# Which engine computes the low parts of the late weights in a decoder block

**Profile.** The page is one execution under the profiler, slowest core; times in us unless marked ns, Lnnn a source line. Parts: engine busy times, 40 slices in busy tenths (PEclk is TensorE's granted clock), DMA queues, the critical chain, the costliest instruction groups (busy, mean ns, idle before and its releaser), DMA issues.

```text
span 791.3 us, 11152 instructions; the slowest of 8 cores (785.7 to 791.3 us)
## 1 busy us (share of the span) xinstructions
PE 765.6 (97%) x4512; PEld 729.0 (92%) x4512; DVE 454.6 (57%) x730; ACT 298.8 (38%) x444; POOL 201.3 (25%) x120
## 2 busy tenths in 40 slices
PE   5899999999999999999999999999999999889997
PEld 5899999999999999999999999988999788668886
DVE  4765353534345363534536352488964558699993
ACT  6742312221131222113122212476524547966660
POOL 1310000010000101000010102656842014478770
PEclk9999999999999999999999999998999999998888
DMA  8326131122113112211311210324432108999970
GB/s 244 123 84 183 54 105 56 54 78 77 60 54 107 54 54 88 73 54 54 107 54 56 98 61 1 113 66 142 135 110 84 38 0 243 308 282 330 330 235 27
DMA packets 26418, 88.52 MB, mean 112 GB/s; under 512 B 2944, under 2 KB 5248, under 8 KB 26368
## 3 DMA queue, kind: packets, MB, share of 16 engines
q1 hardware_dynamic: 26224, 87.46, 35.6%
q10 hardware_dynamic: 144, 0.36, 0.2%
HBM read 87.28 MB, written 0.52 MB: 111 GB/s over the span
## 4 chain that ended last, share of the span: by engine, by line
PE 86%; DVE 7%; ACT 3%; DMA 1%; issue 1%; SPq 1%; POOL 1%; ACTq 0%; DVEq 0%; POOLq 0%
PE ps L1120 28%; PE ps L1122 28%; PE ps L1121 28%; DVE wl L789 2%; DMA h<-in_xT 1%; DVE xl L801 1%; DVE kl L789 1%; DVE xl L789 1%; DVE acc L397 1%; PE ps L1275 1%; DVE h L848 1%; POOL acc L397 1%; ACT xh L500 1%; ACT wh L491 1%; PE ps L1364 0%
## 5 line engine op out<-in xcount | busy, mean ns | idle before, releaser
L1120 PE MATMUL ps<-xh,wh 128*128 128x352 f32 (+1 forms) x832 | 269.5, 324 | 9.4 <-DVE xl L801 9.4
L1121 PE MATMUL ps<-xl,wh 128*128 128x352 f32 (+1 forms) x832 | 268.2, 322 | 0.0
L1122 PE MATMUL ps<-xh,wl 128*128 128x352 f32 (+1 forms) x832 | 268.1, 322 | 0.0
L1120 PEld LDWEIGHTS ps<-xh,wh 128*128 128x128 f32 x832 | 158.6, 191 | 9.7 <-issue 9.3
L1121 PEld LDWEIGHTS ps<-xl,wh 128*128 128x128 f32 x832 | 158.6, 191 | 0.0
L1122 PEld LDWEIGHTS ps<-xh,wl 128*128 128x128 f32 x832 | 158.4, 190 | 0.0
L491 ACT ACTIVATE wh<-wraw 128x1024 fp32r<-128x1024 f32 x110 | 111.2, 1047 | 121.9 <-PE ps L1122 115.5
L449 POOL TENSOR_TENSOR tmp<-tmp,along 128x352 f32<-128x352 f32 x44 | 41.6, 946 | 429.6 <-ACT tmp L561 429.6
L1120 PE MATMUL ps<-kh,wh 128*128 128x352 f32 x352 | 114.0, 324 | 0.1
L1121 PE MATMUL ps<-kl,wh 128*128 128x352 f32 x352 | 113.2, 322 | 0.0
L1122 PE MATMUL ps<-kh,wl 128*128 128x352 f32 x352 | 113.2, 322 | 0.0
(11 more groups left out here) (200 smaller groups left out, 938.9 us busy)
## 6 DMA issues: line engine op xcount, KB each, us to landing
wraw<-in_stream SPq DMA_DIRECT2D x120, 512.0 KB, 4.9
h<-in_stream SPq DMA_DIRECT2D x31, 512.0 KB, 8.3
tmp<-in_stream SPq DMA_DIRECT2D x7, 512.0 KB, 8.6
h<-in_xT SPq DMA_DIRECT2D x8, 352.0 KB, 9.0
wraw<-in_stream SPq DMA_DIRECT2D x4, 256.0 KB, 5.9
out<-hq SPq DMA_DIRECT2D x2, 256.0 KB, 2.2
along<-in_table ACTq DMA_DIRECT2D x1, 352.0 KB, 3.2
consts<-in_smalls SPq DMA_DIRECT2D x1, 81.0 KB, 2.4
```

The costliest lines, as they stand in the source:

```text
L1120: nc.tensor.matmul(o, lhs_hi, rhs_hi, start=start, stop=False)
L1121: nc.tensor.matmul(o, lhs_hi, rhs_lo, start=False, stop=False)
L1122: return nc.tensor.matmul(o, lhs_lo, rhs_hi, start=False, stop=stop)
```

**Starting point.**

| | before |
|---|---|
| time, median of 3 | 793.4 us (790.75 to 872.16) |
| profiled execution, its own time | 793.34 us |
| span of its slowest core (core 6) | 791.3 us |
| spans of cores 0 to 3 | 785.7 to 787.5 us, mean clock 0.993 to 0.998 |
| spans of cores 6 and 7 | 791.3 and 791.1 us, mean clock 0.973 |
| busy on core 6: PE, DVE, ACT, POOL | 765.6, 454.6, 298.8, 201.3 us |

**Task.**

```python
h = h + 0.5 * _swiglu(_rms(h, ffn1_norm[l]), ffn1_w_gate[l], ffn1_w_up[l], ffn1_w_down[l])
u = _rms(h, mix_norm[l]) @ w_in[l]
q, k, v, ca, cg = jnp.split(u, ...)
...   # dilated attention of 8 heads, and a causal convolution of width 31
h = h + jnp.concatenate([attn, conv], axis=-1) @ w_out[l]
h = h + 0.5 * _swiglu(_rms(h, ffn2_norm[l]), ffn2_w_gate[l], ffn2_w_up[l], ffn2_w_down[l])
```

**Modification.** The test that names GpSimd's units is cut to those from the convolution to the first four of the output projection. The low parts of units U_WO + 4 and U_WO + 6, and of the 26 units of the second feed-forward stage that GpSimd had, are computed by VectorE, in its existing loops, which skip a unit only where `lo_by_pool` holds. GpSimd's loop over the second feed-forward stage goes.

```diff
 def lo_by_pool(n):
-    return U_CONV <= n < U_FFN2 and n not in (U_WO + 5, U_WO + 7) or (n >= U_FFN2 and (n - U_FFN2) % 5 in (1, 3))
+    return U_CONV <= n < U_WO + 4
...
                     pool.memset(xl[0:KT * P - KEYS, 4, 0:ATT].bitcast(F32), 0.0).then_inc(v_zero, 1)
-            for n in range(U_FFN2, UNITS):
-                if lo_by_pool(n):
-                    lo_part(n)
```

**Outcome.** The edit saved 0.62% of the run time.

| | before | after |
|---|---|---|
| time, median of 22 | 792.62 us | 790.62 us |
| lowest | 789.93 us | 782.99 us |
| ratio after to before | | 0.9938, 95% interval 0.9911 to 0.9964 |
| profiled execution, its own time | 793.34 us | 790.49 us |
| span of its slowest core | 791.3 us | 788.7 us |

The kernel is 0.6% faster, clear of noise and within 2%. The times after fall into two groups. (The ratio leaves out the other 7: two of 790.08 and 790.18 us, in which all four cores of one die had a mean clock of 0.971 to 0.975, and five of 795.14 to 861.15 us, in which some cores were at 0.960 or lower.)

What follows compares the result with a forecast made beforehand. Transfers were to bound full-clock cores (787.5 to 773 to 779 us, loads 5 us earlier, 10 us lag gone), TensorE those at clock 0.81 (791 to about 787); the slowest core sets the time: 785 us, between 775 and 793.

Steps and rivals of the forecast that it cites:

- VectorE gets faster with more work: Late units: six units were to cost VectorE 8.2 us with all low parts, against 10 to 12 us with roughly three fifths.
- the loads end some 5 us earlier: Late loads: with VectorE faster, the transfer stands next, six units of 0.52 MB at 326 GB/s taking 9.6 us.
- the low parts no longer trail the loads by about 10 us: End of a full-clock core: with this lag gone, it was to go from 787.5 to 773 to 779 us.
- Both terms together: Full-clock core: loads ending some 5 us earlier, and low parts no longer trailing them by about 10 us.
- the 773 us: Lower end of the 773 to 779 us forecast for the end of a core at full clock, from 787.5 us.
- the likelier case: Some core still falls to clock 0.81, where TensorE is saturated: 785 to 790 us; otherwise about 777 us.
- The gain of 3 to 5 us: Core at clock 0.81: only the stretch before 708 us, where VectorE still fed TensorE, gives this back, 791 to about 787.
- The slow side named: Attention tail: 5 added low parts at 1.22 us precede work that releases TensorE, 6 us, giving 799 us.

**Why the time fell by 0.6% and no more.**

The main cause: a VectorE subtraction that starts while GpSimd is subtracting takes 2.4 to 3.4 us, and alone 1.22 us. Taking GpSimd's away makes a core that keeps its clock 7 us faster. But in 14 of the 22 executions after the change the granted clock of some cores falls late in the kernel, mostly of one pair (in the profiled execution to 0.81); TensorE holds those cores, they gain only 2 us, and they set the time. Over the executions with clocks on record (8 before, 22 after), a core with a mean clock of 0.98 or more took a median of 787.1 us before (48 spans) and 779.9 us after (140 spans); a core at 0.965 to 0.98 took 790.2 us before (9) and 788.5 us after (22). Executions without a low-clock core take 783.0 to 785.1 us after, and 790.7 to 793.3 us before; with one pair just below 0.98 they take 790.5 to 791.9 us after, and 792.2 and 793.3 us before.

The single figure of the forecast, 785 us, is close to a gap in the times: no execution took between 785.1 and 790.0 us. The measured median fell into the forecast range because that range, 775 to 793 us, covers both groups; the prediction did call the slower one, at 785 to 790 us, the likelier, but nothing in its rows tells how often the clock falls, so that it came out so is in part luck.

- Forecast: a low part beside GpSimd takes about 3 us, alone 1.22 us; with GpSimd silent VectorE gets faster with more work. Right. After the change every late low part took 1.21 to 1.23 us, and VectorE on core 0 went from 19.76 busy us in 20 to 16.6 to 18.1. With GpSimd set to subtract two idle tiles beside it, nothing else changed, low parts took up to 2.7 us and the kernel 823.67 us. The Trainium skill, SBUF — State Buffer, section "Who interferes with whom", says that a VectorE instruction with two SBUF inputs contends with a GpSimd instruction that reads SBUF, since its second input comes through the read interface the two share. The trace agrees: 2.4 to 3.4 us where VectorE starts beside GpSimd, 1.21 us where it starts alone. What the forecast did not see is that the order counts: a VectorE subtraction that starts up to 1.1 us before GpSimd's keeps its 1.21 us.
- Forecast: VectorE needs 10 to 12 us for a chunk and its transfers 9.6 us, so without the wait for VectorE the loads end some 5 us earlier. Too large. On core 0 before, six chunks from 707.86 to 764.40 us took 9.4 us each, about the pace of the transfers already, whose share was 0.99 to 1.00. The last load of core 0 was issued 5.9 us earlier after the change, but it waited longer behind the others and landed only 1.4 us earlier, at 765.7 us in place of 767.1 (issue, then issue to landing; before, then after):

```profile
L412 SPq DMA_DIRECT2D h<-in_stream x1: 328/328/328, 758.2 to 758.2; - x1
DMA to landing us min/median/max: 8.9/8.9/8.9
...
L412 SPq DMA_DIRECT2D h<-in_stream x1: 328/328/328, 752.3 to 752.3; - x1
DMA to landing us min/median/max: 13.4/13.4/13.4
```

  On the six cores that kept their clock in the profiled execution, the last landing moved between 1.4 us later and 6.9 us earlier, with a median of 3.4 us earlier.
- Forecast: the low parts no longer trail the loads by about 10 us, so a core at full clock ends at 773 to 779 us, and the time is about 777 us where no clock falls. Right in kind, too large. The last low part of core 0 started 5.9 us after the last landing before and 1.4 us after it now (5.7 to 7.1 us and 1.4 to 1.5 us on the six cores), so there were 4 to 6 us to win and not 10:

```profile
772.98 1.21 DVE L789 TENSOR_TENSOR wl<-h,wh 128x1024 fp32r<-128x1024 f32 x1
...
767.12 1.22 DVE L786 TENSOR_TENSOR wl<-h,wh 128x1024 fp32r<-128x1024 f32 x1
```

  Both terms together brought the last low part of core 0 forward by 5.9 us and its end by 6.1 (781.4 against 787.5). Full-clock cores end at a median of 779.9 us, and executions in which no clock fell take 783.0 to 785.1 us: the slowest of the eight cores sets the time, and the time is 1.8 us more than its span. Nor was there as much room under the transfers as the 773 us needed: TensorE takes 8.41 us a chunk at full clock, and with half the bytes loaded core 0 of the profiled execution ran from 700 to 760 us without a gap, and full-clock cores still ended at 774.5 to 778.9 us, 3 us below the median with full loads.
- Forecast: a core at clock 0.81 is held by TensorE and goes from 791 to about 787 us, and that is the likelier case: 785 to 790 us. Right in mechanism, 1 to 2 us short: 788.2 and 788.7 us, time 790.49 us. Two runs show that it is TensorE: with a third of the matmuls left out, cores with a mean clock of 0.971 and 0.972 came down to 777 to 779 us; with half the loads and all the matmuls, two cores at 0.975 and 0.973 stayed at 788 us. The gain of 3 to 5 us was to come from the stretch before 708 us, at full clock. But the clock itself fell about 11 us earlier after the change (on core 6 of the profiled executions it first reads below 1.00 in the row from 704 us before, and in the one from 692 us after, which the last section shows; TensorE's busy us, clock, DMA share, GB/s):

```profile
704.00:708.00 4.00, 3.73 (x16) 0.92 0.99 322
```

  The chunk that took core 6 from 697.4 to 708.6 us before, 11.1 us, takes it 9.71 us after; on core 0, which kept its clock, it takes 8.41 us. By these rows the earlier fall took back about 1.3 us, an estimate from one execution. A chunk at 0.81 was taken as 9 us and is 9.72 us, about as long as its transfers (3.15 MB at 330 GB/s are 9.5 us).
- The slow side named: VectorE's added low parts in the attention tail might delay TensorE by 6 us. They did not: the first matmul of the second stage began at 676.75 us on core 0, against 677.23 before.

That the clock of some cores falls was seen before and after alike (in 4 of the 8 executions before whose clocks are on record, in 14 of 22 after); whether the change makes it more frequent can't be said from these counts, and what makes it fall stays open.

**What to carry to other kernels.**

Where two engines share a job, compare the time of one instruction alone and beside the other before splitting the work; here 66 units on one engine were cheaper than 40 on it and 26 on the other, since a subtraction started beside GpSimd's cost VectorE 1.2 to 2.2 us more. Before counting the gain, look at each core apart: the metric is the slowest, and it may stand at a limit (here TensorE at a clock of 0.81) that the change doesn't touch. And when the transfers are at their limit, part of what an earlier issue wins is lost again in a longer wait for the data: read the landings, not the issues (on core 0, issued 5.9 us earlier and landed 1.4 us earlier).

**What the runs showed of the hardware.**

The granted clock mostly falls in pairs of cores. In the profiled execution after the change cores 6 and 7 fell and cores 4 and 5 of the same die kept 0.998 and 0.993; in others it was 0 and 1, 2 and 3, or 4 and 5. Of the 14 executions after the change with a fallen clock, 10 had it on two cores and 4 on all four of a die. 0.81 lies between TensorE's two levels (1.2 and 2.4 GHz would be 0.50 and 1.00). Before it fell on core 6, TensorE had gone from gaps to none:

```profile
688.00:692.00 4.00, 2.92 (x13) 1.00 0.94 304
692.00:696.00 4.00, 4.00 (x20) 0.95 0.97 284
696.00:700.00 4.00, 4.00 (x18) 0.81 0.96 295
```

(TensorE's busy us, clock, DMA share, GB/s.) Core 0 did the same in that stretch (2.90, then 4.00 and 4.00) and kept 1.00, and core 6 itself had been busy 20.00 us of 20 from 640 to 660 us at 1.00, so a core's own work alone doesn't decide it. The Trainium skill, TensorE: Matmul & The Clock Gate, section "Seeing it yourself", tells of a current limiter that takes a whole die to 13/16 of the clock when three of its cores run dense matmuls. The level agrees (0.81); the extent agrees in 4 of the 14 executions, and in the other 10 two cores of a die fell and two stayed, with all of them running the same matmuls.

With a third of the matmuls left out, one stretch of core 7 had a mean clock of 0.71. That is a mixture and no level of its own: in steps of 2 us the clock stood at 0.81 and, after two steps in which TensorE was busy 0.91 and 0.47 us, at 0.50, the lower of the two levels (columns as above).

```profile
738.00:740.00 2.00, 0.91 (x4) 0.81 1.02 307
740.00:742.00 2.00, 0.47 (x1) 0.73 0.93 317
742.00:744.00 2.00, 2.00 (x6) 0.50 0.99 328
```
